# Adding the two halves of a modulation unit's sums on VectorE before TensorE sums over the partitions

## The diff under test

VectorE adds the odd half to the even half of the buffer, after a wait for the last accumulation. TensorE waits for that addition, and makes one product for each 128 columns in place of two that accumulate.

```diff
             def ada_sums(a, b, lo):
 
-                pe.wait_ge(*at("ada_part", a, DT - 1))
-                part = acc(a)[:].rearrange("p (e n) -> p e n", e=2)
+                pe.wait_ge(*at("ada_sum", a))
                 for m in range(2):
-                    for e in range(2):
-                        ins = pe.matmul(ps[:, b, lo + m:lo + m + 1], part[:, e, P * m:P * (m + 1)], C("ones")[:, 0:1],
-                                        start=(e == 0), stop=(e == 1))
+                    ins = pe.matmul(ps[:, b, lo + m:lo + m + 1], acc(a)[:, P * m:P * (m + 1)], C("ones")[:, 0:1], start=True, stop=True)
                 ins.then_inc(*inc("ada_mm", "ada_mm", a))
...
                     else:
                         dve.wait_ge(*at("ada_part", a, kt - 2))
                         dve.scalar_tensor_tensor(y, w, c, y, ALU.mult, ALU.add).then_inc(*inc("ada_part", "ada_part", a, kt))
+                dve.wait_ge(*at("ada_part", a, DT - 1))
+                dve.tensor_tensor(part[:, 0, :], part[:, 0, :], part[:, 1, :], ALU.add).then_inc(*inc("ada_part", "ada_sum", a))
```

## The computation

```python
mod = jax.nn.silu(c) @ w_ada[l] + b_ada[l]          # c: (1, 1024), w_ada: (1024, 6144)
sh1, sc1, g1, sh2, sc2, g2 = jnp.split(mod, 6, axis=-1)
h = rms_norm(x, g_mix_norm[l]) * (1.0 + sc1[:, None]) + sh1[:, None]
...
x = x + g1[:, None] * mix
h2 = rms_norm(x, g_ffn_norm[l]) * (1.0 + sc2[:, None]) + sh2[:, None]
...
x = x + g2[:, None] * ((jax.nn.silu(gate) * val) @ w_down[l])
```

## Where the time went without the edit

| what | value |
|---|---|
| median of 3 runs | 2660.81 us (2655.16 to 2662.28) |
| profiled execution, time | 2659.2 us |
| profiled execution, span | 2657.9 us |
| TensorE (PE) busy | 2609.7 us, 98% of the span |
| TensorE weight loads (PEld) busy | 2101.8 us, 79% |
| VectorE (DVE) busy | 1229.2 us, 46% |
| ScalarE (ACT) busy | 932.5 us, 35% |
| GpSimd (POOL) busy | 170.1 us, 6% |
| mean granted TensorE clock | 0.988 of full speed |
| chain of waits that ended last | PE 95%, DVE 3%, issue 1%, ACT 1% |

### One profiled run, no edit

How to read it: one execution, slowest core, us unless ns; L and a number is a source line. 1 busy time by engine, 2 the same in 40 slices (tenths; PEclk the granted TensorE clock), 3 DMA queues, 4 the chain that set the end, 5 groups by cost and what they waited for, 6 DMA issues and landing times.

```text
span 2657.9 us, 27876 instructions
## 1 busy us (share of the span) xinstructions
PE 2609.7 (98%) x11670; PEld 2101.8 (79%) x11670; DVE 1229.2 (46%) x1736; ACT 932.5 (35%) x1258; POOL 170.1 (6%) x163
## 2 busy tenths in 40 slices
PE   7999998999999999999999999999999999999998
PEld 5657777888888888887788888888888877888886
DVE  5675446665434333345653333343334456533333
ACT  3434344443323232235643222232222355422221
POOL 0112000000001110000001110011100000011100
PEclk8999899999999999999999999999999999999999
DMA  5423302333232222332222223322223322222231
GB/s 227 152 83 112 98 30 76 112 128 107 101 103 104 95 95 96 111 111 80 74 101 95 95 95 110 101 97 103 98 95 111 109 82 78 97 96 95 95 106 69
DMA packets 41247, 267.22 MB, mean 101 GB/s; under 512 B 5433, under 2 KB 5817, under 8 KB 11682
## 3 DMA queue, kind: packets, MB, share of 16 engines
q1 hardware_dynamic: 37152, 254.82, 27.9%
q0 software_dynamic: 2576, 7.10, 0.8%
q10 hardware_dynamic: 1394, 3.52, 0.3%
HBM read 262.78 MB, written 4.21 MB: 100 GB/s over the span
## 4 chain that ended last, share of the span: by engine, by line
PE 95%; DVE 3%; issue 1%; ACT 1%; DMA 0%; ACTq 0%; DVEq 0%
PE ps L394 28%; PE ps L395 28%; PE ps L396 28%; PE ps L638 1%; PE ps L594 1%; PE ps L874 1%; PE ps L621 1%; PE ps L439 1%; DVE tmp L1587 1%; PE ps L429 1%; PE ps L908 1%; PE ps L518 0%; PE ps L895 0%; PE ps L520 0%; PE ps L519 0%
## 5 line engine op out<-in xcount | busy, mean ns | idle before, releaser
L1503 DVE TENSOR_TENSOR wlo<-raw,whi 128x2048 fp32r<-128x2048 f32 x213 | 488.0, 2291 | 1097.4 <-ACT whi L1046 1097.4
L394 PE MATMUL ps<-ahi,whi 128*128 128x512 f32 x2272 | 899.5, 396 | 12.9 <-DVE alo L1562 11.1
L396 PE MATMUL ps<-alo,whi 128*128 128x512 f32 x2272 | 889.4, 391 | 0.0
L395 PE MATMUL ps<-ahi,wlo 128*128 128x512 f32 x2272 | 889.0, 391 | 0.0
L1046 ACT ACTIVATE whi<-raw 128x2048 fp32r<-128x2048 f32 x213 | 407.6, 1914 | 893.2 <-PE ps L396 893.0
L394 PEld LDWEIGHTS ps<-ahi,whi 128*128 128x128 f32 x2272 | 429.6, 189 | 109.2 <-issue 20.9
L395 PEld LDWEIGHTS ps<-ahi,wlo 128*128 128x128 f32 x2272 | 429.9, 189 | 90.1 <-issue 2.4
L396 PEld LDWEIGHTS ps<-alo,whi 128*128 128x128 f32 x2272 | 429.3, 189 | 90.5
L394 PE MATMUL ps<-hhi,whi 128*128 128x512 f32 x1008 | 393.1, 390 | 3.3 <-DVE hhi L2042 3.3
L395 PE MATMUL ps<-hhi,wlo 128*128 128x512 f32 x1008 | 392.2, 389 | 0.0
L396 PE MATMUL ps<-hlo,whi 128*128 128x512 f32 x880 | 342.3, 389 | 0.0
(11 more groups left out here) (350 smaller groups left out, 1769.1 us busy)
## 6 DMA issues: line engine op xcount, KB each, us to landing
raw<-wstream SPq DMA_DIRECT2D x221, 1024.0 KB, 4.8
raw<-wstream SPq DMA_DIRECT2D x24, 512.0 KB, 5.0
early<-ada_in SPq DMA_DIRECT2D x8, 1024.0 KB, 18.1
strip<-bias_strips POOLq DMA_DIRECT2D x16, 256.0 KB, 3.6
x<-x_in ACTq DMA_DIRECT2D x1, 2048.0 KB, 17.0
bias_strips<-bias_by_distance POOLq DMA_DIRECT2D x1, 2048.0 KB, 15.7
y_out<-x SPq DMA_DIRECT2D x3, 512.0 KB, 2.7
bd<-lru_in ACTq DMA_DIRECT2D x2, 256.0 KB, 4.5
```

The costliest lines, as they stand in the source:

```text
L394: pe.matmul(out, wh, rhi, start=start, stop=False)
L395: pe.matmul(out, wl, rhi, start=False, stop=False)
L396: return pe.matmul(out, wh, rlo, start=False, stop=stop)
L1503: dve.tensor_tensor(lo_of(u)[:], raw[r][:], hi_of(u)[:].bitcast(F32), ALU.subtract).then_inc(*inc("lo_dve", "lo", u))
```

## On the chip

The edit hardly moved the run time (-0.29%).

| | before | after |
|---|---|---|
| median of 6 runs | 2658.74 us (2655.16 to 2662.28) | 2652.47 us (2647.5 to 2653.19) |
| ratio after / before | | 0.9971, 95% interval 0.9959 to 0.9982 |
| profiled execution, span | 2657.9 us | 2648.3 us |
| mean granted TensorE clock | 0.988 | 0.989 |
| PE, PEld busy | 2609.7, 2101.8 us | 2594.5, 2087.8 us |

The change made the kernel faster by 0.29% (7.7 us by the ratio, 6.3 us by the medians). The profiled execution after is one of the shorter ones: the six spans were 2646.2 us at a mean granted clock of 0.990, 2648.3 at 0.989, and 2650.6 to 2651.9 at 0.987.

What follows compares the result with a forecast made beforehand. TensorE was taken to bound the kernel, busy 98% of the span and holding 95% of the chain of waits. Savings of 8.9 us less 2.3 us for additions gave 6.6 us, so 2654 us, between 2646 and 2662.

Steps and rivals of the forecast that it cites:

- What a group of products costs: Each unit's group of eight passes halves: about 0.42 to 0.5 us in later units, 0.9 us early, 8.9 us together.
- unit 19's 1.60 us: The time unit 19's group of products took before; halving it was said to save 0.7 us.
- two early groups: Groups on the chain near the start, 1.71 and 1.88 us at low granted clock, saving 0.9 us each.
- What the addition costs: One 128x256 VectorE addition per unit: an estimated 0.42 us, plus 0.05 us for the new wait.
- The sum of five such prices: Additions at units 6, 7, 9, 12 and one near 280 us, about 0.47 us each, 2.3 us in all.
- Which additions are paid: Only additions whose accumulation is on the chain cost time; most others fall where VectorE has slack.
- The way to the other side: In the first 340 us, longer waits lower TensorE's clock; 21 additions cost 9.9 us: about 2668 us; slower by over 0.3%: 0.07.
- Unit 11's saving is lost: At unit 11, TensorE then waits for VectorE, so that unit's saving from fewer products does not count.
- The savings without the additions: Two products and no addition: 0.44 us per unit on the chain, about 1 us for two early ones, 8 to 9 us.

## Looking back

### Why the prediction came out, and which of its steps did not

The forecast was 2654 us against the 2660.81 us then known, 6.6 us less, with 0.62 for a change within 0.3%. Measured were 2652.47 us, 6.3 us less than before by the medians of six runs each and 7.7 us by the ratio (0.9971, interval 0.9959 to 0.9982). The main cause is that TensorE, 98% busy, makes two instead of four one-column products for each of 21 units: with eight instead of four the kernel took 2682.67 us (+22.6 us), while with the additions kept and four products made it was back at 2661.84 us (ratio 0.9996). It isn't the clock of TensorE: with each run's span multiplied by its mean granted clock, which takes out what the low clock cost, the changed kernel's six runs average 2617.9 us and 38 runs of the kernel before 2625.6 us, 7.7 us apart.

- **What a group of products costs.** The forecast halved the groups: 0.42 to 0.5 us per unit in the later stages, 0.9 us near the start, 8.9 us in all. In the first feed-forward network the group went from 1.00 to 0.56 us, so 0.44 us; the last early group on the chain from 1.88 to 1.03 us. With two products and no addition the kernel was 8.9 us faster than before once the clock is taken out. That held. One reading in it is off by 0.1 us (half of unit 19's 1.60 us is 0.8, not 0.7). Of the two early groups, which were said to lie where the granted clock is low, only the second does by the record (0.50 from 39 to 63 us); for the first, at 23.91 us, only its length of 1.71 us speaks, as the record of the clock begins at 29 us.
- **What the addition costs.** The forecast was 0.42 us and 0.05 us for the wait; one takes 424 ns, the waits of TensorE behind units 9 and 18 grew by 0.4 and 0.5 us, and the last two early accumulations start 3.36 us apart, 0.46 us more than before. The sum of five such prices, 2.3 us, looks too high: with the clock taken out, the additions cost 1.2 us (error 1.4, here and below twice the standard error) where two products are made and 0.9 us (error 1.0) where four are.
- **Which additions are paid.** The forecast named five and let the other sixteen disappear in VectorE's idle time. With three further operations after each addition the kernel lost 7.2 us by the ratios, where five units make 7 us and 21 units would have made 28. With the clock taken out the loss is 5.0 us, so the close agreement with 7 is in part luck, but 28 is out either way. The way to the other side (21 paid additions, 9.9 us, 2668 us) was not what happened.
- **Unit 11's saving is lost.** So it was: TensorE waited 2.4 us for the sines behind it, for 1.2 before. Of that 0.4 us is the lost saving (with two products and no addition the wait was 1.6 us), 0.4 us unit 12's addition, and 0.3 us a longer transfer of unit 12's weights (5.02 us for 4.73). The forecast didn't have this transfer, for which VectorE waits there.
- **The step that failed: the clock was left out of the sum.** The forecast named the clock only as a danger and gave it no term. At the lower level TensorE spent 58.0 us before, 51.2 us after, 41.0 us with two products and no addition and 85.3 us with eight products, one profiled execution each. About half of that is lost where TensorE is the bottleneck (in the kernel before, a unit's four products took 0.84 us outside a low stretch and the next unit's 1.60 us inside one), so of the 9.6 us between the profiled executions 3.4 us are the clock's. The Trainium skill, TensorE: Matmul & The Clock Gate, section "HAM oscillation — how this bites in real kernels", counts the loss in the same way, the time at the low level times (1 - 1.2/2.4). The trace agrees: with that term taken off, the spans of two and of eight products differ from before by -6.9 and +16.8 us, close to the 8 to 9 and 17 to 18 us that the groups alone gave. Over all runs the clock cost 33.8 us before, 32.2 us after (error 2.9), 24.8 us with two products and no addition (error 1.3) and 41.3 us with eight products (error 2.2).

For the changed kernel that failure was small, and smaller on average (1.6 us, not resolved) than in the one profiled pair. Beside it, it was large. The savings without the additions were expected to bring 8 to 9 us and brought 18.6 (2642.55 us), of which about 9 us are the clock's. So removals and additions don't add up: atop four products the additions cost nothing that the runs resolve (the ratio gives -1.1 us, interval -4.0 to +1.9), atop two products 10.9 us by the ratios, with an estimated uncertainty of 4.5 us. Most of the latter, an estimated 7.4 us (error 3.2) by the means of the runs, is low clock and not the additions themselves. That the forecast came so near is therefore in part luck: fewer products took about 9 us of low clock away, and the additions brought some 7 us of it back.

What stays open: what makes the clock fall at a given place. With the same instructions and waits but other numbers in the sums, both the span (2657.9 us) and the time at the low clock (58.0 us) came out as before, so the numbers are not it. With the additions left out in the attention stage alone the kernel was 13.0 us faster than before and 5.3 us faster than the changed one, while the waits of TensorE there shrank by 0.6 us; with the clock taken out the two kernels agree (2617.5 and 2617.9 us). So what these additions cost is low clock, but its size is not resolved (4.0 us, error 4.4), nor is the share outside that stage, and no run changed the clock by itself.

### What to carry to other kernels

On a saturated TensorE, even a product of one column costs its passes (0.11 us each at full clock, 0.44 us for two fp32 products), and an operation that spares two of them is won wherever the other engine has slack; find the few places where it hasn't in the chain of waits, and charge only those. Near the start and in attention, where the clock falls and rises, add a term for it, and test each half of a trade in both settings before adding the halves up: here one and the same addition cost about nothing in one kernel and 10.9 us in another, and most of that was the clock. Take several runs before judging by one trace, as one pair of executions showed 9.6 us and the medians 6.3. And compare span times mean granted clock beside the times: for six of the eight kernels here it scattered less than the spans, and gave each part of the trade a price.

### What the runs showed of the hardware that was not expected

- The time at the lower clock differed between kernels that differ only in a few small instructions. One profiled execution each: 41.0 us (two products), 44.4 (two, the addition in twelve units), 51.2 (two and the addition), 58.0 (two and four dependent operations), 58.0 (four products), 61.4 (four and the addition), 85.3 (eight). Over all runs the loss by the clock was 24.8, 28.2, 32.2, 36.3, 33.8, 32.4 and 41.3 us in the same order; the additions raised it atop two products (24.8 to 32.2 us) and not atop four (33.8 and 32.4 us).
- Six executions of one program, the changed kernel, had mean granted clocks from 0.987 to 0.990 and spans from 2651.9 down to 2646.2 us in that order, so that 5.7 us of scatter go with the clock.
- The kernel of two products without the addition had five times within 1.4 us of one another (2642.42 to 2643.86), while the changed kernel's six spread over 5.7 us and 21 runs of the kernel before over 14.5 us (2653.42 to 2667.89).
